# A combined input projection of eight cores: the RMS norm's division moved behind the products

## Chip, cores and metric

One Trainium2 chip runs the kernel on 8 cores. Every core reads the same weights and a window of tokens of its own, and writes its own part of the outputs; no core waits for another. The metric is device time in microseconds (us) of the slowest core, as the median of several runs. The profile is one profiled execution, on its slowest core (core 6).

## The reference

One step of a one-layer hybrid decoder, for a prompt of 512 tokens and 8 samples of 4 tokens. What the change touches is the first norm and the products that read it:

```python
def rmsnorm(x, g):
    y = x * lax.rsqrt(jnp.mean(x * x, axis=-1, keepdims=True) + EPS)
    return y * g

xn = rmsnorm(x, p['norm_mix_g'])
proj = xn @ p['w_in'] + p['b_in']
gq, gk, gv, gg, ga, mu, mi, mf, mo, rx, ry, gates = split(proj)
```

From `proj` come three mixers (GLA from gq, gk, gv and the small row group ga; mLSTM from mu, mi, mf; RG-LRU from rx), their output gates (gg, mo, ry, gates), then a branch mixture, an output product, a second norm and a convolved feed-forward block. The norm divides every token (a column of the kernel's transposed x) by one number, so (x·g / r) W + b = (x·g W) / r + b.

## The kernel before

**Tiles.** A core holds x transposed: `xr` is 128 partitions x 8 tiles (KD) x 516 columns (512 prompt tokens and 4 sample tokens); 70 of the columns are the core's own. The weights are a stream of 139 *units* u0, u1, ... of 128x1024 fp32 (512 KB), in the order in which products use them. SyncE (SP) issues one DMA for each unit into a ring of `SLOTS` = 7 slots `raw`; a unit whose slot was in use waits until TensorE (PE) has passed the unit that was there (`unit_read`). `EXTRA` adds three slots at the branch product and three at the output product, each opened by a semaphore.

**Split products.** ScalarE (ACT) copies a raw unit to a rounded `whi` (five slots), and VectorE (DVE) or GpSimd (POOL), by `lo_engine`, subtracts it to give `wlo` in the raw slot (L436). x is split the same way into `xnh` and `xnl`. Each product is three matmuls, hi·hi, hi·lo and lo·hi (L510).

**Order.** `FRONT` lists the first products as jobs: small (u0: ga, mi, mf), k0 and k1 (u1, u2), q (u3, u4), v0 to v4 (u5 to u8), mu0 to mu3 (u9 to u12), rx0 to rx3 (u13 to u16), then gg, ry and mo (u17 to u20, u21 to u24, u25 to u28) and six gate jobs; `TAIL` has the rest (br, out, up, down). small, k, mu and rx put 128 features on partitions and all 516 columns in two PSUM banks (halves of 258); q, gg, ry, mo and the gates have the 70 own tokens on partitions, v the tokens of one group. `follow` writes every engine's program in that order: for each job the splits due at it (`rounded_at`, from `COMES`, the job at which a unit's slot is free), the job itself, then the mixer steps that `STEPS` lists for it. So the order on each engine is fixed, and a step that waits holds all behind it on that engine. A job may start when the job two before it has been taken out of PSUM.

**Start.** SP issues x in four parts, then `par` (a table of small parameters, 128x405), the first units and the constants between them. ACT squares the even tiles, DVE the odd ones and adds (L1188, L1190), PE sums over partitions (L537), ACT takes the root (L871), DVE the reciprocal (L1194) and x·g·rstd tile by tile (L1197); ACT rounds each to `xnh` (L877), DVE or POOL subtracts to `xnl` (L443), and small's matmuls on a tile follow. ACT takes small out of PSUM (L886, L887) and PE's step a2 (L598), between k0 and k1, reads its ga. DVE takes k, mu and rx out with bias and `valid` (a column mask) in one operation of each half (L1205), v with its bias (L1220), the gates with theirs; ACT copies q, gg, ry and mo (L899).

Of the kernel before, what the change touches and what calls it, by code (L numbers as in the profile page):

```python
# [32 lines left out]
P = 128  # L33
# [36 lines left out]
for _name, _size in (("g1", 8), ("bk", 2), ("bq", 2), ("bmu", 4), ("brx", 4), ("bgg", 4), ("bry", 4), ("bmo", 4),  # L70
# [38 lines left out]
SLOTS = 7  # L109

EXTRA = ((("br", 0), 3, ("gate", 4)), (("out", 0), 3, ("br", 0)))
# [23 lines left out]
for _u in range(UNITS):  # L135
    for _product, _more, _ in EXTRA:
        if UNIT0[_product] == _u:
            _last.update({_k: -1 for _k in range(len(_last), len(_last) + _more)})
    _k = min(_last, key=_last.get)
    BEFORE.append(_last[_k] if _last[_k] >= 0 else None)  # L140
    VISIT.append(SLOT.count(_k) + 1)
    SLOT.append(_k)
    _last[_k] = _u
COMES = []
for _u in range(UNITS):
    if BEFORE[_u] is not None:
# [12 lines left out]
def lo_engine(u):  # L159

    what = JOBS[OWNER[u]][0]
    if 0 <= u - UNIT0["br", 0] < 2:
        return "pool"
# [8 lines left out]
def left_engine(k):  # L172

    return "pool" if k in (2, 4, 6) else "dve"


LEFT_COUNT = [sum(left_engine(_j) == left_engine(_k) for _j in range(_k + 1)) for _k in range(KD)]
LO_COUNT = {}
for _u in SPLIT:
# [4 lines left out]
    "k0": [("a2", 0)], "v0": [("qturn", 0), ("glog", 0), ("gexp", 0)], "v2": [("gkt", 0), ("mrows", 0)], "v4": [("mrowt", 0)],  # L184
# [10 lines left out]
def layer(nc, io):  # L195
    ctx = ExitStack()
    with ctx:
# [46 lines left out]
        rstd = at("rstd", [P, T], acc_at)  # L244
# [79 lines left out]
        pj = at("pj", [P, NJ, OWN])  # L324

# [133 lines left out]
        def _(sp_):  # L459

            for q in range(4):
                sp_.dma_start(xr[:, 2 * q:2 * q + 2, :], io["x"][:, 2 * q:2 * q + 2, :]).then_inc(s(f"x_in{q}"), 16)
# [3 lines left out]
            for u in range(UNITS):  # L466
                if u == 1:
                    sp_.dma_start(con[:], io["con"]).then_inc(s("consts_in"), 16)
                if u == 2:
# [4 lines left out]
                elif u >= SLOTS:  # L474

                    sp_.wait_ge(s("cno" if SLOT[u] < SLOTS + EXTRA[0][1] else "o2"), 1)
# [10 lines left out]
        def _(pe):  # L487
# [44 lines left out]
            keep_warm(8)  # L532

            for k in range(KD // 2):
                pe.wait_ge(s("pairs"), k + 1)
                for r in range(2):
                    ins = mm(bank(r)[:, 0:HT], warm[:], xsq[:, 2 * k + 1, r * HT:(r + 1) * HT], start=k == 0, stop=k == KD // 2 - 1)  # L537
            ins.then_inc(s("ms_mm"), 1)
            keep_warm(20)

            def job(n, what, i):
# [1337 lines left out]
```

## Time and profile before

| | us |
|---|---|
| median of 3 runs (lowest, highest) | 420.93 (419.68, 421.04) |
| profiled execution, whole time | 422.49 |
| its span, core 6, the slowest | 420.7 |
| spans of the eight cores | 413.6 to 420.7 |
| PE busy in the span | 362.3 (86%) |
| DVE, ACT, POOL busy | 268.6, 226.3, 186.4 |

Between the span and the whole time lie 1.8 us outside the first and the last instruction. A stretch below is named by us from the span's start. In the chain of waits each row is a piece of the path that ended last, in order of time: start, length, engine or DMA, what it writes and its line. In the timeline a row has start, length, engine, line, operation, out<-in, shape, count, and in brackets how long the engine had been idle and what ended that.

### The profile page before, as it was taken

What the parts mean: (1) busy time and instruction counts of PE and PEld (TensorE: products, weight loads), DVE (VectorE), ACT (ScalarE), POOL (GpSimd) and SP (SyncE); (2) the same over time, 40 slices, a digit from 0 to 9 for tenths busy, and PEclk for the clock granted to TensorE, in tenths of its full rate; (3) what the DMA queues carried; (4) which work ended last, traced back from release to release, by engine and by line L of the source; (5) the groups of instructions that cost most, each with busy time, mean ns of one, the idle gap of its engine ahead of it and who ended that gap; (6) DMA issues with size and microseconds to landing.
All of it is one profiled execution on the core that took longest, in us unless ns stands there. A gap on an engine that the chain in (4) does not pass through costs nothing.

```text
span 420.7 us, 5061 instructions; the slowest of 8 cores (413.6 to 420.7 us)
## 1 busy us (share of the span) xinstructions
PE 362.3 (86%) x1796; PEld 244.8 (58%) x1796; DVE 268.6 (64%) x445; ACT 226.3 (54%) x356; POOL 186.4 (44%) x106
## 2 busy tenths in 40 slices
PE   5969999939999999989999769577998878779972
PEld 4758987638999997754544235234454444345640
DVE  2694137981358724679858977866377676787921
ACT  2336285221445325538689427373795767758821
POOL 0559440071225122422700549558665665734670
PEclk9969899969999999999999959998899999988987
DMA  7992130230123116585677999999699999878500
GB/s 192 307 291 89 51 150 2 76 111 14 56 95 101 51 51 190 156 296 202 240 241 235 296 312 260 301 340 332 194 298 327 291 300 278 271 232 274 176 9 26
DMA packets 22832, 81.14 MB, mean 193 GB/s; under 512 B 2888, under 2 KB 3160, under 8 KB 22738
## 3 DMA queue, kind: packets, MB, share of 16 engines
q1 hardware_dynamic: 21344, 76.32, 56.9%
q0 software_dynamic: 880, 3.69, 3.3%
q10 hardware_dynamic: 584, 0.82, 0.5%
q8 instruction: 14, 0.23, 0.2%
q14 instruction: 10, 0.08, 0.1%
HBM read 79.63 MB, written 1.19 MB: 192 GB/s over the span
## 4 chain that ended last, share of the span: by engine, by line
PE 46%; DVE 21%; ACT 12%; DMA 9%; issue 7%; POOL 2%; SPq 1%; DVEq 0%; ACTq 0%
PE ps L510 37%; DMA raw<-w 7%; ACT whi L861 6%; DMA xr<-x 3%; ACT ps L1088 2%; DVE xr L1197 2%; POOL wlo L436 2%; PE ps L710 1%; DVE xg L1603 1%; PE ps L524 1%; DVE rg_i L1458 1%; DVE rg_i L1457 1%; PE ps L640 1%; PE ps L694 1%; DVE hm L1431 1%
## 5 line engine op out<-in xcount | busy, mean ns | idle before, releaser
L436 POOL TENSOR_TENSOR wlo<-raw,whi 128x1024 fp32r<-128x1024 f32 x66 | 169.4, 2580 | 194.2 <-ACT whi L861 194.2
L861 ACT ACTIVATE whi<-raw 128x1024 fp32r<-128x1024 f32 x112 | 115.2, 1053 | 58.0 <-PE ps L510 28.3
L436 DVE TENSOR_TENSOR wlo<-raw,whi 128x1024 fp32r<-128x1024 f32 x46 | 79.5, 1741 | 24.6 <-ACT whi L861 22.6
L510 PE MATMUL ps<-xnh,whi 128*128 128x258 f32 x176 | 39.3, 307 | 11.3 <-DVEq L1222 6.3
L510 PE MATMUL ps<-xnl,whi 128*128 128x258 f32 x176 | 37.4, 296 | 0.0
L510 PE MATMUL ps<-xnh,wlo 128*128 128x258 f32 x176 | 37.3, 295 | 0.0
L510 PEld LDWEIGHTS ps<-xnh,whi 128*128 128x128 f32 x176 | 29.6, 205 | 13.0 <-DVEq L1222 6.7
L510 PE MATMUL ps<-whi,xnh 128*70 128x512 f32 (+3 forms) x88 | 34.1, 388 | 1.5 <-DVE wlo L436 1.4
L510 PE MATMUL ps<-wlo,xnh 128*70 128x512 f32 (+3 forms) x88 | 33.8, 384 | 0.0
L510 PE MATMUL ps<-whi,xnl 128*70 128x512 f32 (+3 forms) x88 | 33.7, 383 | 0.0
L510 PE MATMUL ps<-whi,xn2h 128*70 128x512 f32 x66 | 30.5, 462 | 0.9 <-DVE xn2l L1574 0.9
L510 PEld LDWEIGHTS ps<-xnl,whi 128*128 128x128 f32 x176 | 29.5, 205 | 0.0
L510 PEld LDWEIGHTS ps<-xnh,wlo 128*128 128x128 f32 x176 | 29.2, 202 | 0.0
L1370 DVE SCALAR_TENSOR_TENSOR ps<-frow,par,ps 128x70 f32<-128x70 f32 x88 | 19.6, 291 | 14.6 <-ACT ps L1088 14.2
L510 PE MATMUL ps<-raw,xno 128*70 128x512 f32 x64 | 28.0, 593 | 0.0
L510 PE MATMUL ps<-whi,xn2l 128*70 128x512 f32 x66 | 26.2, 397 | 0.0
L510 PE MATMUL ps<-wlo,xn2h 128*70 128x512 f32 x66 | 26.1, 395 | 0.0
L510 PE MATMUL ps<-raw,xn 128*70 128x512 f32 x44 | 22.1, 628 | 0.0
L510 PE MATMUL ps<-whi,hidh 128*70 128x512 f32 x44 | 19.7, 447 | 2.6 <-POOL wlo L436 2.6
L510 PE MATMUL ps<-wlo,hidh 128*70 128x512 f32 x44 | 19.0, 432 | 0.0
L510 PE MATMUL ps<-whi,hidl 128*70 128x512 f32 x44 | 18.8, 426 | 0.0
L510 PEld LDWEIGHTS ps<-raw,xno 128*70 128x70 f32 x64 | 8.9, 142 | 16.7 <-issue 16.7
(349 smaller groups left out, 629.8 us busy)
## 6 DMA issues: line engine op xcount, KB each, us to landing
raw<-w SPq DMA_DIRECT2D x139, 512.0 KB, 5.8
xr<-x SPq DMA_DIRECT2D x4, 516.0 KB, 8.2
gates<-bgate POOLq DMA_DIRECT2D x1, 840.0 KB, 9.1
wm<-wm POOLq DMA_DIRECT2D x1, 768.0 KB, 12.6
o_C<-cno ACTq DMA_DIRECT2D x1, 516.0 KB
bd<-bd POOLq DMA_DIRECT2D x1, 512.0 KB, 15.5
con<-con SPq DMA_DIRECT2D x1, 455.5 KB, 11.1
xo<-xo POOLq DMA_DIRECT2D x1, 280.0 KB, 8.9
```

The costliest lines, as they stand in the source:

```text
L436: eng.tensor_tensor(wlo[SLOT[u]], raw[SLOT[u]], whi[:, PLACE[u] % HS].bitcast(F32), ALU.subtract)\
L510: ins = mm(*args, **flags)
L524: return nc.tensor.transpose(out, in_, ident[0:k, 0:k])
L640: ins = mm(bank(7)[:, j * 256:(j + 1) * 256], kt[0:n, g, j * P:(j + 1) * P], vt[0:n, g, j * 256:(j + 1) * 256], start=g == 0, stop=g == NG ...
L694: mm(bank(b)[0:n, h * P:(h + 1) * P], mcv[:, h, a:a + n], wm[:, 1, h, :], start=True, stop=True)
L710: ins = mm(bank(4 + h // 2)[:, (h % 2) * (P + 1):(h % 2 + 1) * (P + 1)], kw[0:n, g, h, :], vm[0:n, g, h, :], start=g == 0, stop=g == NG - 1)
L861: func(whi[:, j % HS], raw[SLOT[u]], ACT.Copy).then_inc(s("hi"), 1)
L1088: ins = func(conv_bank(c)[:, j, :], frow[:, f, 0:CONVF], ACT.Identity, scale=par_("fcw", f), bias=par_("fcb", f))
L1197: v.scalar_tensor_tensor(out=xr[:, k, :], in0=xr[:, k, :], scalar=par_("g1", k), in1=rstd[:], op0=ALU.mult, op1=ALU.mult).then_inc(s("xn"), 1)
L1370: return v.scalar_tensor_tensor(out=out, in0=row[:, cols], scalar=w, in1=b, op0=ALU.mult, op1=ALU.add)
L1431: ins = v.scalar_tensor_tensor(out=hm[:, h, :], in0=hm[:, h, :], scalar=par_("gm", h), in1=mrs[:, h, :], op0=ALU.mult, op1=ALU.mult)
L1457: v.tensor_tensor_scan(rg_i[:, i, 0:SEQ], rg_r[:, i, 0:SEQ], rg_t[:, i, 0:SEQ], 0.0, ALU.mult, ALU.add)
```

## The change

The norm's root no longer stands ahead of the products. ACT writes xnh = round(x·g) and DVE xnl = x·g - xnh straight from x, and small's product starts on them. The root is then worked out from the same x (`std`), and DVE makes rv = valid / std, a row repeated on all partitions; `rcol` holds the same numbers with tokens on partitions, made by five small matmuls behind k0. Every evacuation multiplies by rv or rcol instead of adding a bias and masking, or copying.

Where a bias was added on the way out (k, mu, rx), two more matmuls a job now add bias x std into PSUM ahead of the division: `bias` is 65 rows x 1280 columns (three of the rows hold the bias's rounded part, that again, and its remainder), `sm` has 65 rows of std, split in the same way. The ten bias tiles come as one row, `braw`, by a new DMA that ACT issues first: 1280 pieces of 4 bytes out of `par`'s columns. PE waits for these rows (`bias` >= 4) at the end of k0, mu0 and rx0. small is now taken out by DVE, with two copies of its biases to `bif` and one more operation on `sm` behind it. The step mrows on DVE has one more operation over 4x516.

`rv` and `sm` need room: the ring goes from 7 slots to 6, and the seventh, which lies over rv and sm, opens when rx3 has been taken out (`rx_ev` >= 4). In SP's order par and u0 go ahead of x. On POOL the subtractions of xnl are gone (DVE has all eight), u0's `wlo` moves to DVE, memsets move ahead of u1's, and `xno` is a multiplication.

```diff
-SLOTS = 7
-EXTRA = ((("br", 0), 3, ("gate", 4)), (("out", 0), 3, ("br", 0)))
+SLOTS = 6
+EXTRA = ((("gg", 0), 1, ("gg", 0), "rx_ev", 4), (("br", 0), 3, ("gate", 4), "cno", 1), (("out", 0), 3, ("br", 0), "o2", 1))
@@ STEPS
-    "k0": [("a2", 0)], ...
+    "small0": [("ms", 0)], "k0": [("rcol", 0), ("a2", 0)], ...
@@ block.sync
-            for q in range(4):
-                sp_.dma_start(xr[:, 2 * q:2 * q + 2, :], ...)
             sp_.dma_start(par[:], io["par"]).then_inc(s("par_in"), 16)
             for u in range(UNITS):
                 if u == 1:
+                    for q in range(4):
+                        sp_.dma_start(xr[:, 2 * q:2 * q + 2, :], ...)
...
-                elif u >= SLOTS:
-                    sp_.wait_ge(s("cno" if ... else "o2"), 1)
+                elif OPENS[SLOT[u]] is not None:
+                    opened, count = OPENS[SLOT[u]][3:]
+                    sp_.wait_ge(s(opened), count)
@@ block.tensor, job, what in WHOLE
+                    if not plain_end:
+                        if i == 0:
+                            pe.wait_ge(s("bias"), 4)
+                        c = P * BIASED.index((what, i))
+                        for r, dst in enumerate((big, other)):
+                            ins = mm(dst[:, 0:HT], bias[:, c:c + P], sm[:, r * HT:(r + 1) * HT], start=False, stop=True)
@@ block.scalar
+            act.dma_start(braw[:].rearrange("o (n p) -> o n p", p=P),
+                          io["par"][:, PAR["bk"]:PAR["bk"] + len(BIASED)].rearrange("p n -> n p").unsqueeze(0))
...
+                func(xnh[:, k, :], xr[:, k, :], ACT.Copy, scale=par_("g1", k)).then_inc(s("xnh"), 1)
@@ block.vector
+                v.scalar_tensor_tensor(out=xnl[:, k, :], in0=xr[:, k, :], scalar=par_("g1", k), in1=xnh[:, k, :].bitcast(F32),
+                                       op0=ALU.mult, op1=ALU.subtract)
...
+            dve.wait_ge(s("brow_in"), 16)
+            then(v.tensor_copy(bround[:], braw[:]))
+            v.tensor_tensor(bias[64:65, :], braw[:], bround[:].bitcast(F32), ALU.subtract).then_inc(s("bias"), 1)
+            dve.wait_ge(s("consts_in"), 48)
             for r in range(2):
+                then(v.reciprocal(rv[:, half], std[:, half]))
+                ins = v.tensor_tensor(rv[:, half], rv[:, half], valid[:, half], ALU.mult)
...
-                return v.scalar_tensor_tensor(out=out, in0=src, scalar=b, in1=valid[:, cols], op0=ALU.add, op1=ALU.mult)
+                return v.tensor_tensor(out, src, rv[at:at + rows, cols], ALU.mult)
```

How the engines' orders change at the three places that matter. First DVE at the start, before (from the last part of x to the second tile of xnl):

```order
L1188 TENSOR_TENSOR xsq<-xr 128x516 [waits s_x_in3]
L1190 TENSOR_TENSOR xsq<-xsq 128x516 [waits s_sq,s_dve_step]
L1194 RECIPROCAL rstd<-rstd 128x258 [waits s_std,s_par_in]
L1194 RECIPROCAL rstd<-rstd 128x258 [waits s_std]
L1197 SCALAR_TENSOR_TENSOR xr<-xr,par,rstd 128x516 [waits s_dve_step]
L1197 SCALAR_TENSOR_TENSOR xr<-xr,par,rstd 128x516
L443 TENSOR_TENSOR xnl<-xr,xnh 128x516 [waits s_xnh]
```

And after, from the last part of x to the row that completes `bias` and `sm`:

```order
L1222 TENSOR_TENSOR xsq<-xr 128x516 [waits s_x_in3]
L1224 TENSOR_TENSOR xsq<-xsq 128x516 [waits s_sq,s_dve_step]
L1233 CAST bround<-braw 1x1280 [waits s_brow_in]
L1234 TENSOR_TENSOR bias<-braw,bround 1x1280 [waits s_dve_step]
L1239 RECIPROCAL rv<-std 128x258 [waits s_std,s_consts_in]
L1240 TENSOR_TENSOR rv<-rv,valid 128x258 [waits s_dve_step]
L1239 RECIPROCAL rv<-std 128x258 [waits s_std]
L1240 TENSOR_TENSOR rv<-rv,valid 128x258 [waits s_dve_step]
L1246 TENSOR_TENSOR ga<-ps,rv 16x258 [waits s_dve_step,s_job]
...
L1258 COPY bif<-par 4x1 x2
L1263 TENSOR_TENSOR sm<-std,sm 1x516 [waits s_dve_step,s_std]
```

The subtractions of xnl, eight of them, now stand ahead of this and among the squares; the reciprocals stand behind two operations on the bias row; small's evacuation and the last row of sm are DVE's. ACT's order at the start, after (before, it began with the table load and the squares):

```order
L883 DMA braw<-par 1x1280x1
L871 ACT_TABLE_LOAD
L871 ACTIVATE spare<-tiny 70x1 [waits s_warm]
L880 ACTIVATE whi<-raw_168 128x1024 [waits s_ring0]
L893 ACTIVATE xnh<-xr,par 128x516 [waits s_x_in0,s_par_in]
...
L899 ACTIVATE bias<-braw 1x1280 [waits s_bias,s_brow_in]
L900 ACTIVATE bias<-braw 1x1280
L903 ACTIVATE std<-ps,tiny 128x258 [waits s_first_mm]
```

The new DMA is first, and the roots now stand behind two copies of what it brings. Last SP's queue around u17, where the raw names carry the slot: before, u16 to u21,

```order
L477 DMA raw2_163<-w 128x1024 [waits s_unit_read]
L477 DMA raw3_164<-w 128x1024 [waits s_unit_read]
L477 DMA raw4_165<-w 128x1024 [waits s_unit_read]
L477 DMA raw5_166<-w 128x1024 [waits s_unit_read]
L477 DMA raw6_167<-w 128x1024 [waits s_unit_read]
L477 DMA raw0_161<-w 128x1024 [waits s_unit_read]
```

and after, the same six units:

```order
L480 DMA raw4_172<-w 128x1024 [waits s_unit_read]
L480 DMA raw6_174<-w 128x1024 [waits s_rx_ev]
L480 DMA raw5_173<-w 128x1024 [waits s_unit_read]
L480 DMA raw0_168<-w 128x1024 [waits s_unit_read]
L480 DMA raw1_169<-w 128x1024 [waits s_unit_read]
L480 DMA raw2_170<-w 128x1024 [waits s_unit_read]
```

u17 goes to the slot that opens late, and u18 to u21 stand behind it in the same queue, though their own slots come free as before. Accordingly the splits of u17 to u24 are all due at gg0.

## Rows read from the trace of the kernel before

**Rows 1.** The page: its header and busy us of each engine.

```profile
span 420.7 us, 5061 instructions; the slowest of 8 cores (413.6 to 420.7 us)
PE 362.3 (86%) x1796; PEld 244.8 (58%) x1796; DVE 268.6 (64%) x445; ACT 226.3 (54%) x356; POOL 186.4 (44%) x106
```

**Rows 2.** By stretch: length; busy of PE, PEld, DVE, ACT, POOL; clock; DMA share; GB/s.

```profile
50.70:91.70 41.00, 34.37 (x173) 25.43 (x171) 29.66 (x59) 20.51 (x36) 11.95 (x7) 0.96 0.23 78
91.70:159.90 68.20, 68.20 (x535) 66.07 (x536) 32.96 (x66) 23.38 (x36) 16.70 (x11) 0.97 0.20 63
159.90:171.10 11.20, 11.20 (x65) 8.02 (x66) 3.85 (x5) 5.20 (x6) 4.75 (x2) 1.00 0.62 189
```

**Rows 3.** The chain that ended last: start us, us, what.

```profile
2.13 10.79 DMA xr<-x
...
14.44 2.10 PE ps L537 x4
...
16.56 0.49 ACT rstd L871
...
50.99 4.27 DMA raw<-w
...
90.80 0.69 DVE vt L1220
...
159.90 5.70 PE ps L510 x24
```

**Rows 4.** Timeline of DVE and POOL: operations that ran alone and beside each other.

```profile
24.63 0.74 DVE L1197 SCALAR_TENSOR_TENSOR xr<-xr,par,rstd 128x516 f32<-128x516 f32 x1
...
28.88 2.44 DVE L1197 SCALAR_TENSOR_TENSOR xr<-xr,par,rstd 128x516 f32<-128x516 f32 x2
...
29.09 1.67 POOL L443 TENSOR_TENSOR xnl<-xr,xnh 128x516 fp32r<-128x516 f32 x1 [1.30 <-ACT xnh L877]
...
86.12 2.27 DVE L1312 TENSOR_SCALAR lz<-par 128x4 f32<-128x4 f32 x1
```

**Rows 5.** Groups by shape: busy us, mean ns of one | idle before, releaser.

```profile
L1194 DVE RECIPROCAL rstd<-rstd 128x258 f32<-128x258 f32 x2 | 3.4, 1736 | 2.8 <-ACT rstd L871 2.8
L1205 DVE SCALAR_TENSOR_TENSOR kf<-ps,par,valid 128x258 f32<-128x258 f32 x4 | 1.7, 476 | 8.2 <-PE ps L510 8.2
```

**Rows 6.** Timeline of PE: a2, then k1, then the start of q.

```profile
41.19 1.01 PE L598 MATMUL ps<-ga,wa 16*128 16x446 f32 x2
...
43.28 0.51 PE L510 MATMUL ps<-xnh,whi 128*128 128x258 f32 x2
...
50.68 0.28 PE L510 MATMUL ps<-whi,xnh 128*70 128x256 f32 x1
```

**Rows 7.** Timeline at the end of rx3 and in gg.

```profile
156.26 0.88 DVE L1205 SCALAR_TENSOR_TENSOR rrow<-ps,par,valid 128x258 f32<-128x258 f32 x2 [5.07 <-PE ps L510]
...
161.51 1.23 DVE L436 TENSOR_TENSOR wlo<-raw,whi 128x1024 fp32r<-128x1024 f32 x1 [0.89 <-ACT whi L861]
...
162.92 2.41 POOL L436 TENSOR_TENSOR wlo<-raw,whi 128x1024 fp32r<-128x1024 f32 x1 [8.40 <-ACT whi L861]
```

**Rows 8.** The DMA issued at 114.3 us (u17), and its landing.

```profile
L477 SPq DMA_DIRECT2D raw<-w x1: 327/327/327, 114.3 to 114.3; - x1
...
DMA to landing us min/median/max: 3.3/3.3/3.3
```

**Rows 9.** Timeline of ACT: the first part of x is in.

```profile
6.18 0.63 ACT L868 ACTIVATE xsq<-xr 128x516 f32<-128x516 f32 x1 [3.94 <-DMA xr<-x]
```

**Rows 10.** DMA queues from 245.5 to 247 us: packets, MB, share of 16 engines.

```profile
q1 hardware_dynamic: 102, 0.36, 62.4%
q10 hardware_dynamic: 109, 0.22, 38.2%
```

**Rows 11.** DMA queues from 248.8 to 249.2 us.

```profile
q1 hardware_dynamic: 24, 0.09, 76.7%
q10 hardware_dynamic: 142, 0.03, 37.3%
```

More of the change, by code:

```diff
@@ L168, in lo_engine @@
     return "dve" if what == "down" and u % 3 else "pool"
-def left_engine(k):
-    return "pool" if k in (2, 4, 6) else "dve"
-LEFT_COUNT = [sum(left_engine(_j) == left_engine(_k) for _j in range(_k + 1)) for _k in range(KD)]
+BIASED = [("k", 0), ("k", 1)] + [("mu", _i) for _i in range(4)] + [("rx", _i) for _i in range(4)]
+B_ROWS = 2 * 32 + 1
 LO_COUNT = {}
@@ L531, in _, with ms, rcols @@
             pe.wait_ge(s("warm"), 1)
[L532 to L539, printed above, removed]
+            keep_warm(24)
+            def ms(_):
+                for k in range(KD // 2):
+                    pe.wait_ge(s("pairs"), k + 1)
+                    for r in range(2):
+                        ins = mm(bank(4 + r)[:, 0:HT], warm[:], xsq[:, 2 * k + 1, r * HT:(r + 1) * HT], start=k == 0,
+                                 stop=k == KD // 2 - 1)
+                ins.then_inc(s("first_mm"), 1)
+            def rcols(_):
+                pe.wait_ge(s("rstd"), 1)
+                for g, (a, m) in enumerate(GROUPS + [(PRE, OWN)]):
+                    ins = mm(bank(7)[0:m, g:g + 1], rv[0:1, a:a + m], warm[0:1, 0:1], start=True, stop=True)
+                ins.then_inc(s("first_mm"), 1)
             def job(n, what, i):
@@ L898, in job @@
                         act.wait_ge(s("turn_mm"), 1)
-                    then(func(tq[:, slot, 0:m], big[0:OWN, 0:m], ACT.Copy))
+                    then(func(tq[:, slot, 0:m], big[0:OWN, 0:m], ACT.Copy, scale=rcol[0:OWN, NG:NG + 1]))
                     act.nop().then_inc(s("tq"), 1)
@@ L909, in glog @@
                 func(lz[:, 0], par_("lam", 0, 4), ACT.Abs)
-                then(func(rsp[:], rf[:], ACT.Abs))
+                then(func(rsp[:], rf[:], ACT.Abs, bias=bif[:, 1:2]))
                 func(lz[:, 0], lz[:, 0], ACT.Exp, scale=-1.0).then_inc(s("lam_exp"), 1)
@@ L1210, in job @@
                     return
                 dve.wait_ge(s("job"), n + 1)
[L1212 to L1215 removed]
+                if what == "small":
+                    for dst, r, m in ((ga, R_GA, RANK), (rf, R_MF, H), (ri, R_MI, H)):
+                        scaled(dst[:, 0:HT], big[r:r + m, 0:HT], slice(0, HT), r, m)
+                        ins = scaled(dst[:, HT:T], other[r:r + m, 0:HT], slice(HT, T), r, m)
+                    for col, row in enumerate((R_MI, R_MF)):
+                        ins = v.tensor_copy(bif[:, col:col + 1], par[row:row + H, PAR["bsmall"]:PAR["bsmall"] + 1])
+                    then(ins)
+                    dve.nop().then_inc(s("small_ev"), 1)
+                    dve.nop().then_inc(job_done(n)[0], 1)
+                    dve.wait_ge(s("std"), 3)
+                    v.tensor_tensor(sm[32:33], std[32:33], sm[32:33].bitcast(F32), ALU.subtract).then_inc(s("bias"), 1)
+                elif what == "k":
+                    scaled(kf[:, i, 0:HT], big[:, 0:HT], slice(0, HT))
+                    scaled(kf[:, i, HT:T], other[:, 0:HT], slice(HT, T)).then_inc(job_done(n)[0], 1)
@@ L1219, in job @@
                     dst = vt[0:m, i, :] if i < NG else vo[:]
-                    then(v.tensor_tensor(dst, big[0:m, :], bv[0:m, :], ALU.add))
+                    then(v.scalar_tensor_tensor(out=dst, in0=big[0:m, :], scalar=rcol[0:m, i:i + 1], in1=bv[0:m, :],
+                                                op0=ALU.mult, op1=ALU.add))
                     dve.nop().then_inc(s("vt"), 1)
@@ L1652, in _ @@
             g.memset(qz[:], 0.0)
-            for k in range(KD - 2, KD):
-                pool.wait_ge(s("xnl_" + left_engine(k)), LEFT_COUNT[k])
-            then(g.tensor_copy(xno[:], xr[:, :, own]))
+            split(rounded_at(-1)[0:2])
+            pool.wait_ge(s("par_in"), 16)
+            then(g.tensor_tensor(xno[:], xr[:, :, own], spread(par_("g1", 0, KD), OWN), ALU.mult))
+            pool.wait_ge(s("xnl"), KD)
+            pool.wait_ge(s("pairs"), KD // 2)
             g.memset(mrow[:, :, 0:CW - 1], 0.0)
             then(g.memset(vmo[:, :, P:P + 1], 1.0))
-            pool.wait_ge(s("par_in"), 16)
             def state_in(row, name):
```

177 lines of the change are left out of this document (98 added, 79 removed).

## The prediction

> **What bounds the kernel now.** I first read the page [rows 1]: TensorE is busy for 86% of the span, and no other engine for more than 64%, so PE time counts wherever PE runs without a gap. That is a mean over stages, so next I read the table of stretches [rows 2] against the chain of waits [rows 3]. Four stages matter here.
>
> The start, up to q's first matmul at 50.68 [rows 6], is a serial chain: x lands (2.13 + 10.79), the squares are summed (2.10), the root (0.49), reciprocal and scaling on DVE, and only then small's products [rows 3]. From 50.7 to 91.7 PE is busy for 34.4 of 41.0 us [rows 2], and the chain runs through the load of u9, the GLA decay on ACT and DVE, mrows on DVE, and ends with the evacuation of v at 90.80, which lets mu0 start [rows 3]. From 91.7 to 159.9 PE is busy for all of 68.20 us [rows 2]: what is added on PE there is added to the time. gg0 then takes 5.70 us from 159.90 [rows 3] and PE stays full to 171.1. Behind that everything hangs on PE's progress through the ring (a unit is requested when PE passes an older one), so I let a shift at 171 pass to the end in full.
>
> **1. The start.** In the changed order par (202.5 KB) and u0 (512 KB) go ahead of x. The four parts of x (516 KB each) came from 6.18 [rows 9] to 12.92 [rows 3], 2.25 us apart, so 715 KB more take 3.1 us: the parts come at about 9.3, 11.5, 13.8 and 16.0. DVE then owes eight subtractions of 0.74 (the same kind of operation as in [rows 4]) and four pairs of squares and additions, 1.45 each by the same row: 11.7 us, from 10.2 on, so until 21.9 if nothing stops it. Something does. An operation of DVE with two SBUF inputs that meets a tensor operation of POOL waits for it: two of them took 2.44 us instead of 1.48 while POOL's 1.67 us ran, and a four-column operation took 2.27 beside POOL's subtraction [rows 4]. POOL now starts u1's wlo (2.41 [rows 7]) at about 20.3, after its DMA issues and memsets, and xno (about 1.7, as POOL's row in [rows 4]) behind it, just beside DVE's last four operations. I take 3.8 of these 4.1 us: squares done at 25.7. Then 2.10 for the sum and 0.85 for two roots [rows 3], two reciprocals of 1.74 [rows 5] and two multiplications of 0.43, and 0.6 for one more meeting with POOL: rv is ready at 33.4. small leaves PSUM in six operations of 0.4 (0.48 is the wider one's [rows 5]): 35.8. Two copies and sm's last row (0.7) follow, and POOL's next wlo stands beside them (2.4 of waiting): PE's `bias` wait at the end of k0 falls at about 39.0. Without any meeting it would fall at 32.8.
>
> PE itself is early: small's products end near 20, and k0's can run from the sum on. So k0 ends with that wait, then 0.25 for two bias matmuls, 0.7 for the rcol matmuls, 2.1 for a2 (41.19 to 43.28) and 5.75 for k1 (43.28 to 50.68 took 7.4, part of it at a lower clock) [rows 6]: q starts at 47.7 instead of 50.68, **-3.0**. Bounds: -9.2 with no meeting; -1.2 with k1 at its old 7.4.
>
> The bias row itself comes by 1280 pieces of 4 bytes on ACT's queue while SP's queue is full. Where two queues were both full with large packets they took turns, 102 to 109 [rows 10]; where ACT's queue held small ones, 142 of them went beside 24 of SP's in 0.4 us [rows 11]. At that rate 1280 need 3.6 us, and they are there long before 25.7: 0.
>
> The Trainium skill (DMA: Bandwidth & Descriptors, "Rules for kernel authors") speaks against this load: a strided last dimension becomes one descriptor for each element, and it advises to rearrange. The same page ("Queues, rings and completion order") has each engine drain a whole packet of several descriptors before it turns to the next queue, which would make the load cheap, as [rows 11] does; the sum would be the same with it.
>
> **2. The first load behind q.** ACT's glog stands behind u9's whi, and u9's load was the chain's piece of 4.27 us [rows 3]. With seven slots it is issued when PE enters u3, with six when PE enters u4, 1.4 us later (q's two units take 2.8). The load is already last there: **+1.3**.
>
> **3. mrows.** One more DVE operation, 4x516, in a stretch whose end DVE sets [rows 3]. An operation over 516 columns took 0.74 [rows 4], one over 258 took 0.48 [rows 5]; this one has 516 columns and one input, and I take **+0.6**, between these two.
>
> **4. Bias matmuls.** mu and rx are eight jobs, 16 more matmuls of 258 columns, in the stretch where PE has no gap [rows 2]. 24 matmuls of 512 columns took 5.70 [rows 3], so 258 columns take 0.12: **+1.9**. The evacuations keep their count and shape, and a multiplication costs what the add and mask cost (476 ns [rows 5]).
>
> **5. The ring at gg0.** Before, u17 was issued at 114.3 and landed 3.3 us later [rows 8]; u18 to u22 followed in a quiet stretch (DMA share 0.20 [rows 2]). Now u17 goes to the slot over rv and sm and waits for rx3's evacuation: 156.26 + 0.88 [rows 7] + 0.2 for the sample columns, 157.4. SP works in order, so u18 to u22 stand behind that wait although their slots are free. u17 lands at 160.7 (3.3 [rows 8]), is copied by ACT (1.1) and subtracted by DVE (1.23 [rows 7]): 163.1 to 163.6, and PE, which entered gg0 at 159.90, waits. The next three units land 1.4 to 2.25 us apart (0.58 MB in 1.5 us [rows 10], and x's pace above); u20 lands at 164.9 to 167.5 and needs 1.1 and POOL's 2.41 [rows 7] and then 1.4 on PE. The end of gg0 falls between 169.8 and 172.4; the middle, 171.1, against 165.60 [rows 3] is **+5.5**, with bounds of +4.2 and +6.8. Before, the loads of u17 to u22 hid under rx; nothing hides them now, and what is late next (u23 on) starts later by about the same, since its slots come free with PE's progress.
>
> The rest has one answer: PSUM's use, the tiles' sizes and the tail's instructions are unchanged, and rcol's copies lie beside PE work.
>
> **Sum.** -3.0 + 1.3 + 0.6 + 1.9 + 5.5 = +6.3 us. The profiled execution took 422.49, 1.8 over its span, and would become 428.8; the median of the runs shown is 1.6 lower, 420.93, and I put the same sum on it: **427.2**.
>
> **Rivals.** *A, the forecast*: 427.2. *B, the start goes free.* If DVE ends its squares before POOL starts (POOL's issues and memsets end after 21.9 rather than at 20.3) and sm's row slips past the next wlo, q starts at 41.5 and part 1 is -9.2: 420.93 + 0.1 = 421.0. For it: POOL waits for the last part of x before anything else, and its five DMA issues take time. Against: the meetings are frequent, a four-column operation lost 2.1 us [rows 4], and POOL has four wlo to make at the start. It decides once q starts before 42.7, since then the sum is below +1.3. This is the case that is not slower. *C, the ring's hole is cheap.* If the DMA engines give u17 to u20 at the fast end and the tail's load-bound parts, which were waiting before, take up half of the hole, part 5 is +2.5: 424.2; together with B, 418, faster. For it: behind 171 the chain held DMA pieces too. Against: u23 and later are requested only as PE goes on. It decides from the point where fewer than 3 us of the hole reach the end. *D, the bias row is late.* If the queues take turns piece by piece, as they did with large packets [rows 10], each piece waits for a packet of SP's (1.5 us x 16 x 62.4% / 102 = 0.15 us). Should the row's ten tiles be spread over ten engines, that is 128 turns, 19 us, and with POOL's five loads as a third queue the row lands at 25 to 31; ACT's roots and DVE's reciprocals stand behind it, 4.5 us later: 431.7. Against it are [rows 11]. That the change does not do what it says, and small still waits for the root, is excluded by its order: the matmuls stand ahead of the sum, so I give it nothing.
>
> **Chances.** A 0.57 (424.5 to 430.5, from the bounds of parts 1 and 5 without B's), B 0.15, C 0.12, B with C 0.04, D 0.07, something worse at the start or the ring 0.05. The range of 8 in 10 leaves out B with C, half of B, most of D and the last: 420.5 to 431.5. 0.3% (1.3 us) is about what a measurement of this kernel can tell from no change; faster by more: 0.12 (B with C and a part of B); within: 0.14 (the rest of B and a part of C); slower: 0.74.
>
> **What would show it.** In the changed profile: x's parts at 9 to 16 us; small's matmuls from about 11; DVE rows near 21 to 25 and near 36 stretched beside POOL's wlo (B: none stretched); k0's last matmul released by sm's row at 39; q at 47.7. The load of u9 issued 1.4 us after q's start. PE without a gap from mu0 to rx3 and 1.9 us longer. SP silent from u16 to the evacuation of rx3, then six issues in a row; gg0 some 5.5 us later against the end of rx3. The bias row landed before 12 us (D: after 25). The prediction is wrong if the stretch from 50 to 92 is set by something other than the load and DVE's chain, if the clock falls where PE waits in gg0, or if the tail gives back what gg0 lost.

## The result, and the profile after

| | before | after |
|---|---|---|
| median of 4 runs, us (lowest, highest) | 420.72 (419.68, 421.04) | 444.27 (440.49, 446.06) |
| ratio as recorded, 95% interval (the two medians give 1.056) | | 1.0535 [1.0488, 1.0583] |
| profiled execution, whole time | 422.49 | 442.68 |
| spans of the cores | 413.6 to 420.7 | 432.1 to 440.9 |

The change costs 23.5 us by the medians (20.2 between the two profiled spans), where 6.3 were forecast. The page of after, its header, busy times and queues (packets, MB, share of 16 engines):

```profile
span 440.9 us, 5116 instructions; the slowest of 8 cores (432.1 to 440.9 us)
PE 364.5 (83%) x1818; PEld 246.9 (56%) x1818; DVE 281.0 (64%) x459; ACT 227.6 (52%) x354; POOL 182.5 (41%) x102
...
q10 hardware_dynamic: 1874, 0.82, 0.7%
```

PE has 2.2 us more of work than in [rows 1], and DVE 12.4; neither makes 20. ACT's queue (q10) has 1290 packets more than before the change (584 there) and the same 0.82 MB: these are the 1280 pieces and ten more, each of four bytes. So the time lies in waits. To see where, I took the same points in every core's trace: the first matmul of a job (in the first column that of k0's bias), in us from the span's start, as the mean of the eight cores. All runs of this study stand in it, for later use. In some executions the cores of one die run slower at a lower clock, whatever the kernel, so the ratios use the other executions alone, and b_contig, whose profiled execution was slowed on cores 6 and 7 from mu0 on, is read up to mu0 and has no ratio.

| run | first bias matmul | q | mu0 | rx3's last | mC | span | ratio to before |
|---|---|---|---|---|---|---|---|
| before | - | 49.0 | 89.3 | 153.8 | 163.3 | 416.4 | 1 |
| after | 42.3 | 57.2 | 100.8 | 167.4 | 183.7 | 436.2 | 1.0535 |
| b_sp | 41.3 | 56.0 | 99.8 | 166.0 | 182.3 | 435.9 | 1.048 [1.026, 1.070] |
| b_contig | 38.1 | 52.5 | 96.3 | - | - | - | - |
| r_ry | 42.8 | 57.5 | 101.2 | 167.7 | 177.4 | 430.8 | 1.032 [1.027, 1.037] |
| r7 | 41.1 | 56.0 | 97.0 | 163.4 | 173.2 | 425.5 | 1.022 [1.011, 1.033] |
| c1_ring7_row | 37.5 | 52.7 | 94.1 | 160.7 | 170.4 | 423.0 | 1.013 [1.010, 1.015] |
| c2_sm_early | 32.6 | 51.1 | 92.2 | 158.7 | 168.4 | 420.1 | 1.009 [1.006, 1.013] |
| c3_warm | 38.1 | 51.3 | 92.4 | 159.1 | 168.9 | 422.1 | 1.010 [1.007, 1.014] |
| c4_pool_late | 31.2 | 49.7 | 90.9 | 157.8 | 167.5 | 420.0 | 1.006 [1.004, 1.008] |
| d0_ga_first | 31.2 | 49.3 | 90.5 | 157.0 | 166.7 | 418.5 | 1.008 [1.005, 1.011] |
| d1_bias_dve | - | 49.3 | 90.4 | 156.2 | 165.7 | 417.7 | 1.008 [1.004, 1.011] |
| d2_a2_late | - | 47.8 | 90.7 | 156.8 | 166.3 | 419.7 | 1.006 [1.004, 1.009] |
| d3_a2_late_pool | - | 44.8 | 87.4 | 153.8 | 163.3 | 416.0 | 1.000 [0.997, 1.003] |
| e1_before_lam | - | 48.8 | 82.8 | 146.1 | 155.6 | 408.9 | 0.981 [0.977, 0.985] |
| e2_d3_lam | - | 44.3 | 80.1 | 145.8 | 155.3 | 408.5 | 0.982 [0.978, 0.987] |
| e3_warm_a2 | 30.8 | 47.6 | 88.8 | 155.7 | 165.4 | 417.6 | 1.005 [1.002, 1.008] |

Of the mean span's +19.8, the start (up to q) has +8.2, q to mu0 +3.3, mu0 to rx3's last matmul +2.0, from there to mC +6.8, and all the rest -0.5 (from times before rounding): a delay at mC does go through to the end almost in full. In c2, c4, d0 and e3 PE comes to the first of these points without a wait; in the others it waits there for the bias.

**The start.** The chain of waits of after, on its slowest core (2), from the first row on (start, us, what), answers to [rows 3]:

```profile
0.75 32.88 DMA braw<-par
33.63 0.02 issue
33.66 1.27 ACT bias L899
34.93 0.01 issue
34.94 1.27 ACT bias L900
36.21 0.03 issue
36.24 0.49 ACT std L903
...
44.44 2.18 DVE sm L1263
46.62 0.04 issue
46.66 0.80 PE ps L582 x2
47.46 1.98 PE ps L550 x10
49.43 1.70 PE ps L617 x2
...
53.38 6.63 PE ps L513 x41
```

x is no longer in the chain. The bias row of 5 KB is, for 32.88 us: rival D. The timeline of DVE shows that the rest of my working held: the squares are done at 25.83 (25.7 in the prediction), stretched by POOL's work as expected, and then DVE waits for the row:

```profile
20.19 4.32 DVE L1224 TENSOR_TENSOR xsq<-xsq 128x516 f32<-128x516 f32 x1
24.43 0.68 DVE L1222 TENSOR_TENSOR xsq<-xr 128x516 f32<-128x516 f32 x1
25.14 0.69 DVE L1224 TENSOR_TENSOR xsq<-xsq 128x516 f32<-128x516 f32 x1
33.66 0.81 DVE L1233 CAST bround<-braw 1x1280 fp32r<-1x1280 f32 x1 [7.82 <-DMA braw<-par]
```

The row came at 24.5, 26.3, 33.7, 31.8, 31.2, 30.1, 30.0 and 26.0 us on cores 0 to 7, and q follows it: it starts at 53.9 on core 0 and at 60.9 on core 2. Here are the queues on core 2, SP's (q1) and ACT's (q10) from 4 to 8 us, and then with POOL's (q0) from 24 to 30:

```profile
q1 hardware_dynamic: 191, 0.72, 88.6%
q10 hardware_dynamic: 597, 0.00, 9.7%
...
q0 software_dynamic: 282, 1.23, 61.7%
q1 hardware_dynamic: 161, 0.58, 35.5%
...
q10 hardware_dynamic: 21, 0.00, 0.2%
```

At first three pieces go for each packet of SP's. On this core 997 of the 1290 are through by 16 us and 1258 by 24; the last 32 take until 33.3. The row counts only when its last piece is there. Turns of a whole packet of pieces, which the prediction also weighed, would fit the first of these two windows, not the second (21 pieces beside 443 packets). The rows do not tell over which DMA engines the pieces were spread, so why the last ones are that slow stays open. The windows of core 2 (length, busy PE, PEld, DVE, ACT, POOL, clock, DMA share, GB/s):

```profile
34.40:46.60 12.20, 0.00 (x1) 0.00 (x0) 10.84 (x15) 7.78 (x10) 7.28 (x3) 0.71 0.01 3
46.60:61.10 14.50, 14.44 (x72) 12.41 (x73) 2.27 (x7) 1.06 (x1) 2.37 (x1) 0.65 0.11 37
61.10:104.40 43.30, 34.47 (x171) 25.21 (x169) 30.32 (x60) 20.70 (x36) 11.85 (x7) 0.92 0.22 73
104.40:171.00 66.60, 66.60 (x520) 64.77 (x521) 25.93 (x60) 18.99 (x31) 11.93 (x9) 0.97 0.08 25
171.00:193.20 22.20, 16.72 (x98) 11.88 (x97) 12.39 (x11) 10.23 (x11) 10.46 (x4) 0.92 0.71 237
```

PE stands for 12.2 us, and then needs 14.5 us, at a mean granted clock of 0.65, for what the prediction had put at 8.8. The third and fourth rows answer to [rows 2]. The fourth shows the DMA share of 0.08 where it was 0.20: u17 to u22 are not loaded there any more. The timeline where they are:

```profile
171.96 14.95 SPq L480 DMA_DIRECT2D raw<-w  x10
...
177.31 1.06 ACT L880 ACTIVATE whi<-raw 128x1024 fp32r<-128x1024 f32 x1 [2.00 <-DMA raw<-w]
178.40 1.23 DVE L444 TENSOR_TENSOR wlo<-raw,whi 128x1024 fp32r<-128x1024 f32 x1 [2.99 <-ACT whi L880]
...
179.77 0.67 PE L513 MATMUL ps<-whi,xnh 128*70 128x512 f32 x1 [5.08 <-DVE wlo L444]
```

u17 is issued when rx3 has been taken out and lands 5.3 us later (3.3 in [rows 8]); PE waits for 5.08 us, and begins gg0 at half clock (0.67 for a matmul that took 0.45 as the first of gg0 before the change; the later ones 0.63 and, from 183.1 on, 0.39 to 0.40). The next three units land 1.6 to 1.8 us apart, inside the prediction's 1.4 to 2.25.

### The profile page after: what moved, and what is told of

Read it like the earlier page. It is cut to its first block, busy times and chain, and to the rows that moved or that the text cites. A ratio compares the mean times of both kernels' runs of the same rounds, so it can differ in the third digit from the quotient of the medians.

```text
span 440.9 us, 5116 instructions; the slowest of 8 cores (432.1 to 440.9 us)
## 1 busy us (share of the span) xinstructions
PE 364.5 (83%) x1818; PEld 246.9 (56%) x1818; DVE 281.0 (64%) x459; ACT 227.6 (52%) x354; POOL 182.5 (41%) x102
## 4 chain that ended last, share of the span: by engine, by line
PE 37%; DVE 21%; ACT 16%; DMA 12%; issue 8%; POOL 4%; SPq 0%; DVEq 0%; ACTq 0%
PE ps L513 28%; ACT whi L880 7%; DMA braw<-par 7%; DMA raw<-w 4%; POOL wlo L444 4%; DVE wlo L444 3%; ACT ps L1113 3%; DVE mixt L1571 2%; PE ps L527 1%; DVE acc L1434 1%; PE ps L729 1%; DVE xg L1667 1%; DVE rg_i L1521 1%; ACT tq L1135 1%; PE ps L659 1%
## 5 line engine op out<-in xcount | busy, mean ns | idle before, releaser
L444 DVE TENSOR_TENSOR wlo<-raw,whi 128x1024 fp32r<-128x1024 f32 x47 | 88.0, 1886 | 28.6 <-ACT whi L880 26.3
L513 PE MATMUL ps<-whi,xnh 128*70 128x512 f32 (+3 forms) x88 | 35.7, 406 | 7.4 <-DVE wlo L444 5.8
L513 PE MATMUL ps<-xnl,whi 128*128 128x258 f32 x176 | 37.5, 296 | 0.0
L513 PE MATMUL ps<-xnh,wlo 128*128 128x258 f32 x176 | 37.2, 294 | 0.0
L513 PEld LDWEIGHTS ps<-xnh,whi 128*128 128x128 f32 x176 | 29.9, 207 | 12.2 <-DVEq L1274 7.4
L513 PE MATMUL ps<-wlo,xnh 128*70 128x512 f32 (+3 forms) x88 | 34.9, 396 | 0.0
L513 PE MATMUL ps<-whi,xnl 128*70 128x512 f32 (+3 forms) x88 | 34.6, 393 | 0.0
L513 PE MATMUL ps<-wlo,xn2h 128*70 128x512 f32 x66 | 26.3, 398 | 0.0
L513 PEld LDWEIGHTS ps<-whi,xnh 128*70 128x70 f32 (+2 forms) x88 | 13.8, 157 | 16.3 <-issue 7.2
L513 PE MATMUL ps<-whi,hidh 128*70 128x512 f32 x44 | 18.0, 410 | 5.7 <-POOL wlo L444 4.1
L513 PEld LDWEIGHTS ps<-whi,xnl 128*70 128x70 f32 (+2 forms) x88 | 13.9, 158 | 6.8 <-issue 0.9
```

What stands on the lines that cost most here:

```text
L444: eng.tensor_tensor(wlo[SLOT[u]], raw[SLOT[u]], whi[:, PLACE[u] % HS].bitcast(F32), ALU.subtract)\
L513: ins = mm(*args, **flags)
```

## The experiments

Each run is the changed kernel with the edits shown; `...` marks what is cut from a line or an edit. The first four ran on one chip, c1 to c4 on a second and the others on a third, each time with the kernel before beside them, with which the ratio compares (medians 422.4 us on the second, 420.8 and 420.9 on the third). b_sp's ratio is wide (two runs, 4.2 us apart), and I read the first four by the table of stages.

**b_sp, b_contig: the bias row.**

```diff
@@ b_sp: block.scalar -> block.sync, ahead of par
-            act.dma_start(braw[:]..., io["par"][:, ...]...)
+            sp_.dma_start(braw[:]..., io["par"][:, ...]...)
@@ b_contig
-            act.dma_start(braw[:]..., io["par"][:, PAR["bk"]:PAR["bk"] + len(BIASED)].rearrange("p n -> n p").unsqueeze(0))
+            act.dma_start(braw[:]..., io["con"][0:10, 0:P].unsqueeze(0))
```

> The changed kernel with one edit: the bias row braw (1280 pieces of 4 bytes) is loaded on SyncE's queue, ahead of par, instead of on ScalarE's queue. Theory of turns: in the changed kernel the row landed between 24.5 and 33.7 us (mean of the cores 29.2) only because its pieces take turns with SyncE's large packets; in SyncE's own queue, with nothing to take turns with, it lands before 8 us, par and x land about 1.5 us later, PE's bias wait ends at about 38 instead of a mean of 42.3, q starts at about 53 instead of 57.2, and the time falls by 3 to 5 us, to about 440. Rival, the pieces are slow in themselves: the row takes some 20 us in that queue too, x lands over 15 us later, and the time grows by 10 or more. Rival, the chain behind it holds anyway: no change within 1 us.

> The changed kernel with one edit: braw is still loaded on ScalarE's queue, but from ten contiguous pieces of 512 bytes of the constants' array, so the bias row holds other numbers than the biases (the outputs are not the reference's). Theory of turns: ten pieces need few turns, the row lands before 8 us, x is not delayed, the bias wait ends at 37 to 38.5 (core 0 of the changed kernel, where the row landed at 24.5, had 38.5), q starts at about 53, the time falls by 4 to 5 us. Rival, the load as such or its queue is late: the row still lands at 24 to 34 us and the time stays at 444.

Measured: in SP's own queue all pieces go in the first stretch. The queue in b_sp from 2 to 4 us (core 6; 1310 packets, of which 1290 are under 512 bytes):

```profile
DMA packets 1310, 0.04 MB, mean 19 GB/s; under 512 B 1290, under 2 KB 1310, under 8 KB 1310
```

So the pieces are fast by themselves, about 2 us for all, and the 24 to 34 us came from sharing the DMA engines with the other queues. x came 2 to 3 us later, small started at 13.8 instead of 11.4 (means), and that gave back most of the gain: the bias wait ended at 41.3, q started at 56.0. The forecast of 38 and 53 for this run was too low, by x's delay and by a slower sum on PE, and of the 3 to 5 us in all nothing shows (mean span 435.9 against 436.2). In b_contig, with ten pieces and no delay to x, the bias wait ended at 38.1 and q started at 52.5, as expected: the wait is 4.3 us earlier and q 4.6, which is the row's part, and the rival (the queue as such is late) falls.

**r_ry, r7: the ring.**

```diff
@@ r_ry
-EXTRA = ((("gg", 0), 1, ("gg", 0), "rx_ev", 4), ...
+EXTRA = ((("ry", 0), 1, ("gg", 0), "rx_ev", 4), ...
@@ r7: also SLOTS = 7 and no such entry in EXTRA
-        rv = at("rv", [P, T], rv_at)
-        sm = at("sm", [B_ROWS, T], rv_at + LINE, F32R)
+        rv = at("rv", [P, T], dab_at)
+        sm = at("sm", [B_ROWS, T], msq_at, F32R)
```

> The changed kernel with one edit: the seventh slot joins the ring at ry0 (u21) instead of gg0 (u17), still opened by rx3's evacuation; u17 to u20 are loaded in the six slots. Theory of the held queue: from the last matmul of rx3 to the first of mC it takes 9.5 us as before the change instead of a mean of 16.3, u21 is issued near 171 and has 10 us until it is wanted; the time falls by 6 to 7 us, to about 437.5. Rival, the hole moves: ry0 waits for u21, and the time falls by less than 3. Rival, the tail is bound by loads and takes the gain back: less than 3, with the gain visible at mC and gone at the gates.

> The changed kernel with one edit: the ring has seven slots throughout, as before the change; rv and sm lie over four tiles of the mLSTM output (dab, hm, msq, mrs) that are written only after rx3. Theory: as in the kernel with the slot at ry0, and in addition u9's load is issued one unit of q earlier, so that from q to mu0 it takes 1.4 us less than the changed kernel's 43.6 (before the change 40.3); the time falls by 8 us, to about 436. Rival: the stretch from q to mu0 is longer because of the DVE operations alone, and the time falls by no more than the run with the slot at ry0.

Measured: from rx3's last matmul to mC 9.7 us in both (after 16.3, before 9.5). In r_ry 6.6 us are gained there and most of it is still there at the end (its mean span is 5.4 below after, with q 0.3 later); u21, issued at 169.0 on core 6, has landed at 172.2 and leaves no hole at ry0. r7 takes 41.0 us from q to mu0, 2.6 less than after, where I had expected 1.4. The rest of that is in u9's load. With six slots it is issued 1.7 us after q's start instead of 0.3 (means), the 1.4 expected, and it also takes 4.6 us to land instead of 3.3 in r7 (3.6 before the change), with u8's load, issued 1.4 us ahead of it, still under way. The ring's two costs are 6.8 and 2.6 us, and moving 4 KB of buffers (of each partition) to tiles that are idle until then removes both.

**c1 to c4, d0: what is left of the start.** c1 is r7 with the row on SP's queue behind x; each further run adds its edit to c1 (c3) or to the one before it (c2, c4, d0).

```diff
@@ c2: block.vector; its place before was behind small's evacuation
             dve.wait_ge(s("consts_in"), 48)
+            dve.wait_ge(s("std"), 3)
+            v.tensor_tensor(sm[32:33], std[32:33], sm[32:33].bitcast(F32), ALU.subtract).then_inc(s("bias"), 1)
@@ c3 (on c1): block.tensor
+                            if what == "k":
+                                keep_warm(16)
                             pe.wait_ge(s("bias"), 4)
@@ c4 (on c2): block.gpsimd
+            pool.wait_ge(s("pairs"), KD // 2)
             split(rounded_at(-1)[0:2])
@@ d0 (on c4): block.scalar
-            split(first[2:])
+            split(first[2:4])
...
                     func(ga[:], ga[:], ACT.Identity, ...).then_inc(s("small_ev"), 1)
+                    split(first[4:])
```

> Two edits to the changed kernel: seven slots with rv and sm over the mLSTM tiles, and the bias row on SyncE's queue behind the four parts of x. If the two causes are separate, their gains add: the row lands by about 20 us without delaying x, the bias wait ends at about 38, q starts at about 52.5 (the run with contiguous pieces had 52.5), from q to mu0 41.0, from rx3's last matmul to mC 9.7 us, span about 417 + 3 to 5, that is 420 to 423 against a mean of 416.4 before the change. Rival: the early row shifts the work into a clash with u1's load and the start gains nothing; q stays at 56 to 57.

> The kernel of the run before this one, with DVE's last row of sm moved from behind small's evacuation to ahead of the reciprocals. Theory: k0's wait for the bias is set only by that row's place behind six evacuations; moved, bias is complete near 29, before PE reaches the wait (34), PE then waits for rv and ga instead, some 2 us, and keeps its clock: q starts at 44 to 46 instead of 52.5, and the spans fall by 7 to 8 us. Rival: the rcol matmuls and a2 wait for rv and ga until 36 to 37 and the clock falls as before: q at 49 to 51, 2 to 3 us.

> The kernel of the first run of this call, with 32 dummy matmuls (16 of keep_warm, 3.8 us at full clock) on PE between k0's products and its wait for the bias, and nothing else. Theory: a2, the rcol matmuls and k1 took 14.4 us behind the wait, not 8.7, because PE had stood idle for 4 us or more and worked at a granted clock of 0.60 to 0.65; with the idle time filled q comes about 9.5 to 11 us after the first bias matmul, 4 us earlier than in the run without, at 48 to 49. Rival: the matmuls behind the wait are slow for what they are (one row or 16 rows deep), and the 14.4 us stay.

> The kernel with the early row of sm, and POOL's first wlo (u1) and xno held back until DVE has added the last squares. Theory: DVE's addition at 20.2 us took 4.3 us instead of 0.7 because POOL's wlo and xno ran beside it; held back, the squares are done at 21.5 to 22 instead of 25, the root follows at once and the start gains up to 3 us, unless POOL's work then falls beside DVE's multiplications by valid, which would give 2 of it back; q at 42 to 46. Rival: DVE loses the same time later, q does not move.

> The kernel of the run with POOL held back, with one edit on ScalarE: the copy of u4 to whi stands behind the operation that adds ga's bias, not ahead of it. Theory: with the bias row out of the way q still starts at 49.7 us because a2 waits for ga, ga's operation stands behind u4's copy, and u4's load lands only near 38; moved, ga is ready near 36, q starts at 46.5 to 47.5, from there on nothing changes (q to mu0 41.2, mu0 to the end of rx3 66.9), and the time falls by 2 to 3 us. Rival: PE's own order or its low clock holds q: less than 1 us.

Measured: c1 adds the two gains: q at 52.7, span 423.0. In c2 the bias is complete at 28.9 to 30.5, as forecast, and PE passes it at 32.6 without a wait, but q comes only at 51.1, as the rival had it. Its chain of waits on core 3 shows why:

```profile
19.52 19.30 DMA raw<-w
38.82 0.02 issue
38.84 0.02 ACT whi L881
38.87 0.94 issue
39.80 0.72 ACT ga L912
40.52 0.04 issue
40.56 1.85 PE ps L618 x2
```

a2 needs ga, ga's bias is ACT's, and ACT stands at the copy of u4, whose load is the last of the start. d0 moves that copy: a2 begins at 37.2 us (mean of the cores; before the change 40.6). Yet q comes at 49.3, hardly earlier than c4's 49.7 and not at the 46.5 to 47.5 expected: from a2 to q it takes 12.2 us, as in c2 and after, and not 8.3 as before the change. c4 has its squares done 3.2 us earlier than c2, as forecast, but gives only 1.4 us at the first bias matmul and 1.3 at q. In c3 the dummies gave 1.4 us instead of 4, with 11.4 from a2 to q. The ratios of c2, c4 and d0 can't be told apart; their stages can.

**e3: the clock.** d0 with the idle time ahead of the rcol step filled:

```diff
             def rcols(_):
+                keep_warm(20)
                 pe.wait_ge(s("rstd"), 1)
```

> The run with ga's operation moved (d0), with 20 dummy matmuls (4.8 us) on PE between k0's last matmul and the rcol step, where PE stood idle. Theory of the clock: a2 and the first part of k1 ran at half clock because PE had been idle before; with the dummies a2 still begins at 37 to 38 and q comes 8.5 to 10 us later instead of 12.2: q at 46.5 to 47.5, 2 to 3 us earlier. Rival: the clock falls over a2's and rcol's own thin matmuls, whatever stood ahead, and the 12.2 us stay, as the 11.4 of the earlier run with dummies ahead of the bias wait suggest.

Measured: 9.9 us from a2 to q on average, q at 47.6. By core it is 8.2 twice, 9.7 three times and about 11.3 three times. Core 0 (8.2) and core 2 (11.2), windows as above, and what PE waited for on core 2:

```profile
37.00:41.00 4.00, 3.99 (x23) 3.16 (x24) 2.12 (x1) 2.91 (x3) 2.65 (x2) 1.00 0.19 62
41.00:45.00 4.00, 4.00 (x36) 4.00 (x35) 1.39 (x6) 0.00 (x0) 2.69 (x1) 1.00 0.23 93
...
37.00:41.00 4.00, 2.79 (x13) 1.66 (x12) 1.24 (x5) 2.62 (x3) 1.48 (x1) 0.90 0.40 162
41.00:45.00 4.00, 4.00 (x19) 4.00 (x19) 2.90 (x6) 1.06 (x1) 3.07 (x2) 0.50 0.34 131
...
38.55 1.01 PE L619 MATMUL ps<-ga,wa 16*128 16x446 f32 x2 [1.21 <-ACT ga L913]
```

Core 0 kept a granted clock of 1.00 (2.4 GHz) and did 36 matmuls from 41 to 45 us; core 2 had stood idle for 1.2 of the 4 us before and fell to 0.50 (1.2 GHz), with 19. The matmuls are the same, so the 3.9 us between 12.2 and 8.3 are the clock after idle time, and 2.3 of them came back with the dummies. The rival, thin matmuls that lower the clock by themselves, falls on core 0. The three groups of cores follow PE's one stop between 32 and 41 us: none on core 4 and 0.2 us on core 0 (8.2 us from a2 to q), 0.6 to 1.0 us on cores 5, 7 and 1 (9.7), 1.2 to 1.7 us on cores 2, 3 and 6 (11.3).

**d1, d2, d3: without the bias matmuls.** Nothing is left out of the result: DVE adds bias x valid in SBUF behind the multiplication by rv, in k, mu and rx.

```diff
@@ d1: r7 without braw, bias, sm and their matmuls
+                    v.scalar_tensor_tensor(out=c, in0=valid[:, 0:SEQ], scalar=b, in1=c, op0=ALU.mult, op1=ALU.add)
+                    then(v.tensor_scalar(row[:, i, m_sample], row[:, i, m_sample], b, None, ALU.add))
...
@@ d2, on d1
-    ... "k0": [("rcol", 0), ("a2", 0)], ...
+    ... "k1": [("rcol", 0), ("a2", 0)], ...
@@ d3, on d2: c4's wait on POOL
```

> The changed kernel with seven slots (rv over the mLSTM tiles) and without any of the bias machinery: no bias row, no sm, no bias matmuls; DVE adds bias x valid to k, mu and rx in SBUF behind the multiplication by rv. Nothing is left out of the result. Theory: from mu0 to the end of rx3 it takes 64.5 us again instead of 66.9 (16 matmuls of 0.12), k0 no longer waits for anything but weights, a2 waits for ga (36 to 38) and q starts at 47 to 49; the time is that of the kernel before within 2 us. Rival: the added DVE operations (0.7 to 0.8 each, ten jobs) delay the mixers' steps and PE gets gaps between mu0 and rx3, which cost more than the 2 us saved.

> The run before this one with the steps rcol and a2 moved from behind k0 to behind k1 on every engine. Theory: nothing that k1 needs waits for the root, so PE runs small, the sum, k0 and k1 without a gap and q starts at 43 to 45, 4 to 5 us before the 49.0 of the kernel before the change; the stretch from q to mu0 keeps its 41 us, and the time is 3 to 5 us below before: ratio 0.988 to 0.993. Rival: k1's banks are free only when small has left PSUM at 35 to 36 (k1 is the third job), and q comes at 45 to 47: 1 to 3 us. Rival: glog's load-bound start or the DVE chain up to mu0 does not follow q, and mu0 comes where it came before.

> The run before this one with POOL's first wlo and xno held back until the last squares are added, as in the earlier run. Theory: the squares are done 3 us earlier and the root with them, small leaves PSUM 1 to 3 us earlier, and q and the end gain up to 1.5 us over the run before. Rival: u1's wlo is now late for k0 (it is ready at 24 to 25), PE waits for it, and nothing is gained.

Measured: d3 starts q at 44.8, 4.2 us before the kernel before, and mu0 only 1.9 before it; at rx3's end nothing is left. d1 needs 65.8 us from mu0 to there (before 64.5, after 66.5), d2 and d3 66.1 and 66.4, so the added operations cost about what the matmuls had, against the 64.5 expected. The chain of d3 on core 0 names the place:

```profile
118.05 0.84 DVE mrow L1233 x3
119.02 1.75 DVE mrow L1279
120.77 0.15 DVE mrow L1281
...
136.76 1.08 PE ps L692 x8
```

L1279 is the added operation on mu3, stretched to 1.75, and the chain behind it reaches PE at mown: the rival. In d2, whose q at 47.8 missed the 43 to 45 expected, k1 waits for small's evacuation (k1 is the third job), also a rival.

**e1, e2: the block ahead of mu0.** In [rows 4] a four-column operation takes 2.27 us at 86.12. It is one of 16 on RG-LRU constants that stand ahead of v's last evacuations in DVE's order, and that nobody wants before gate2. e1 is the *kernel before* with only this:

```diff
-    "mu3": [...], "rx1": [("mown", 0)], ...
+    "mu3": [...], "rx0": [("lam", 0)], "rx1": [("mown", 0)], ...
@@ block.vector, mrows
+            def lam(_):
+
                 dve.wait_ge(s("lam_exp"), 1)
...
```

> The kernel before the change with one edit on VectorE: the block of four-column operations on the RG-LRU's decay constants (L1304 to L1315, from 81.7 to 90.8 us) moves from the end of mrows to behind rx0, where they are not wanted yet. Theory: they, stretched beside POOL's subtractions, are what holds v's evacuation and so mu0 at 91.7 while PE stands still from 85.3 on; moved, mu0 starts at 84 to 86 and the end comes 4 to 6 us earlier: ratio 0.986 to 0.991. Rival: wbc on ScalarE, or the load of mu's units, is late next, and mu0 gains less than 2.

> The run with the bias added by DVE, a2 behind k1 and POOL held back (which equalled the kernel before), with the same block moved behind rx0. Theory: from q to mu0 it takes 36 to 37 us instead of 42.6, mu0 starts at 81 to 82, and the time is 5 to 8 us below before: ratio 0.981 to 0.988. Rival: the mixers' steps behind mu0 (the added operation on mu3 was already late by 1 us) take the gain back, and the ratio is 0.99 to 1.0.

Measured: e1 is at 0.981 of before, 412.85 against 420.91 us, more than forecast; from q to mu0 34.0 us instead of 40.3, and 63.3 from mu0 to rx3's end. The chain on its slowest core has no DVE wait between q's mixer steps and the end of v:

```profile
70.10 0.70 DVE vt L1220
...
71.00 11.28 PE ps L510 x48
82.28 0.38 PE ps L524 x6
82.66 1.53 PE ps L612 x8
84.19 5.96 PE ps L510 x48
```

e2, d3 with the same edit, is at 0.982: q to mu0 35.8, mu0 to rx3's end 65.7. Both beat both kernels; between the two the intervals tell no difference, so the changed norm, in d3's form, adds nothing that can be told to the better kernel either.

## Why the prediction was wrong, point by point

The direction was right, the size was not: 427.2 (420.5 to 431.5) against 444.27.

1. **The start**, -3.0: measured +8.2. Two steps of it failed, and the base that it counts from was one core's.
   - "At that rate 1280 need 3.6 us, and they are there long before 25.7: 0." The rate was read from 0.4 us of [rows 11], where small pieces went to memory beside large ones on their way in (no run tests whether the direction matters). Here the row came after 29.2 us, as the mean of the cores. Rival D had the place and the size (25 to 31 us, 4.5 us later; b_contig gives 4.3 at the wait and 4.6 at q), and that sharing with the other queues is the reason; I gave it 0.07. Its count of one turn for each piece is not what the trace shows at first: the rate at the start of the load was indeed high (597 pieces in 4 us beside 191 packets); the last pieces set the end.
   - "0.7 for the rcol matmuls, 2.1 for a2 and 5.75 for k1". On core 0, where the row came before the squares were done, the bias wait ended at 38.5 (39.0 in the prediction), so the size of the DVE chain with its meetings with POOL was right. (Its terms add up to 33.6 for rv, not 33.4, and without any meeting to 32.2, not 32.8; neither bears on the miss.) But q came 15.4 us after that instead of 8.7, and 14.8 as the mean of the cores: rcol took 1.9 instead of 0.7, and a2 and k1 ran at half clock for a good part, since PE had stood idle for 5 to 12 us. e3 shows this term. The prediction named the clock as a risk in gg0 only.
   - The base. The -3.0 counts from 50.68 on core 6; the mean of the cores is 49.0, 1.7 us less, so that q at 47.7 would have been -1.3 on this scale.
2. **u9's load**, +1.3: r7 gives 2.6. The mechanism was right, the size half: the later issue is 1.4 of them, and 1.2 are the load's own length (4.6 us instead of 3.3), which the prediction had left as it was.
3. **mrows**, +0.6: what r7 leaves between q and mu0 is 0.7 (41.0 against 40.3). The size agrees; no run has this operation alone.
4. **Bias matmuls**, +1.9: +2.0 between mu0 and rx3's end, each pair 0.24 to 0.25. Right.
5. **The ring at gg0**, +5.5: +6.8, at the upper bound. u17 landed in 5.3 us, not 3.3, and PE restarted at half clock. r_ry, which only frees the queue, takes 6.6 of it back. The prediction's 1:1 passage to the end held (-0.5 over the rest), so rival C falls.

Rival B had the bias wait without any meeting of DVE and POOL. The meetings came (4.32 us for an addition of 0.70), but even c2 and d0, where k0's bias is passed at 31 to 33 without a wait, start q at 49 to 51: what is late next is ga and then the clock, so moving the wait to B's 32.8 does not bring B's 41.5. b_contig splits the start's miss. Behind its bias wait q takes 14.5 us instead of 8.7 (+5.8), the wait itself ends at 38.1 instead of 39.0 (-0.9), the base is 1.7 lower, and after adds the late row (+4.6): -3.0 + 5.8 - 0.9 + 1.7 + 4.6 = +8.2, the measured value.

## What to carry to other kernels

A load counts from its last piece: many small descriptors beside busy queues can be fast at first and still land late, so put them into the queue they would compete with, behind what is urgent (c1), or make them few and contiguous (b_contig). When a slot opens late, look at what is queued behind it in the same queue, and give the late slot to a unit far enough on. Taking a wait off PE's path is worth only what the next one leaves, and an idle stretch on PE can be paid twice, once as time and once as clock (e3, and the start of gg0). Look at the operations that stand ahead of the releasing one for no reason but their place in the order: here moving them was worth 8.1 us (e1), where the prediction hoped for 3.0 from the earlier start.

## What the runs showed of the hardware

1290 packets of four bytes passed in about 2 us at the head of SP's queue, and took until 24 to 34 us on a second queue beside full ones. When six units were asked for within 3.6 us after silence they landed in 5.3 to 10.1 us, a lone one in 3.3. PE at 0.50 of its clock did 19 matmuls in 4 us where a core beside it did 36, in the same program and the same microseconds, after an idle time of 1.2 us. And DVE's additions with two SBUF inputs were stretched from 0.70 to 4.32 us beside POOL, over two of POOL's operations in a row.
